# Four of the 24 adaLN weight chunks computed later, inside the two transpose phases

**Trace summary.** One profiled execution on the slowest core, in us unless ns is written; L12 is line 12 of the kernel. 1 busy time (PEld: TensorE's weight loads), 2 busy tenths in 40 slices (PEclk: granted clock), 3 DMA queues, 4 the chain that ended last, 5 costly groups with the idle time before them and its releaser, 6 DMA issues.

```text
span 8394.5 us, 95514 instructions; the slowest of 8 cores (8216.6 to 8394.5 us)
## 1 busy us (share of the span) xinstructions
PE 6210.3 (74%) x39618; PEld 3297.8 (39%) x39618; DVE 2494.7 (30%) x4167; ACT 769.4 (9%) x1427; POOL 594.6 (7%) x455
## 2 busy tenths in 40 slices
PE   2233322886668699999999819875877999999993
PEld 0011111444446444444444304363664444444441
DVE  0000001322212333343333452212233433433335
ACT  0000001202101200000000021111111000000000
POOL 0000000000000000000000000000000001000000
PEclk7666666998889799999999959987988999999996
DMA  9999998796999599999999938878996999999993
GB/s 160 164 168 165 161 163 125 81 82 58 92 123 90 99 156 142 148 143 143 146 140 148 147 120 83 79 76 84 136 134 88 153 140 147 140 148 147 139 147 118
DMA packets 1244542, 1074.73 MB, mean 128 GB/s; under 512 B 10450, under 2 KB 1108562, under 8 KB 1215186
## 3 DMA queue, kind: packets, MB, share of 16 engines
q0 software_dynamic: 1225392, 944.27, 90.1%
q1 hardware_dynamic: 18724, 124.36, 4.2%
HBM read 1975.09 MB, written 37.75 MB: 240 GB/s over the span
## 4 chain that ended last, share of the span: by engine, by line
PE 66%; another core or an unknown queue 13%; DMA 11%; DVE 5%; ACT 2%; issue 2%; SPq 0%; DVEq 0%; ACTq 0%; POOL 0%; POOLq 0%
PE ps L811 14%; PE ps L764 14%; PE ps L772 14%; PE ps L283 5%; DMA sb_W<-w_in 3%; PE ps L553 3%; PE ps L688 2%; PE ps L424 2%; PE ps L411 2%; PE ps L459 2%; PE ps L690 2%; DMA sb_W<-w_out 2%; PE ps L592 2%; PE ps L768 2%
## 5 line engine op out<-in xcount | busy, mean ns | idle before, releaser
L821 DVE TENSOR_TENSOR sb_big<-sb_big,ps 128x512 f32<-128x512 f32 x1344 | 918.5, 687 | 270.8 <-PE ps L811 270.8
L811 PE MATMUL ps<-sb_W,sb_act 128*128 128x512 bf16 x3200 | 787.2, 379 | 22.6 <-DVE sb_act L800 22.6
L764 PE MATMUL ps<-sb_actT,sb_W 128*128 128x512 bf16 x3456 | 775.5, 381 | 0.0
L772 PE MATMUL ps<-sb_actT,sb_W 128*128 128x512 bf16 x3328 | 742.5, 379 | 0.0
L811 PE MATMUL ps<-sb_Wx,sb_act 128*128 128x512 bf16 x2304 | 598.8, 379 | 22.7 <-DVE sb_act L800 16.9
L283 PE MATMUL ps<-sb_Wx,sb_cT 128*128 128x512 bf16 x960 | 238.6, 411 | 490.5 <-DMA sb_Wx<-w_ada 490.5
L283 PE MATMUL ps<-sb_W,sb_cT 128*128 128x512 bf16 x576 | 154.7, 434 | 497.2 <-DMA sb_Wx<-w_ada 497.2
L772 PE MATMUL ps<-sb_actT,sb_Wx 128*128 128x512 bf16 x2176 | 491.0, 382 | 27.5 <-DMA sb_Wx<-w_up 27.5
L764 PEld LDWEIGHTS ps<-sb_actT,sb_W 128*128 128x128 bf16 x3456 | 338.2, 98 | 419.0 <-issue 5.5
L779 DVE SCALAR_TENSOR_TENSOR sb_g<-ps,sb_fcwt,sb_g 128x511 f32<-128x511 f32 x172 | 128.9, 750 | 1236.2 <-ACT sb_g L776 1236.2
L811 PEld LDWEIGHTS ps<-sb_W,sb_act 128*128 128x128 bf16 x3200 | 311.5, 98 | 405.7 <-issue 33.8
(11 more groups left out here) (172 smaller groups left out, 5552.1 us busy)
## 6 DMA issues: line engine op xcount, KB each, us to landing
sb_W<-w_up POOLq DMA_DIRECT2D x106, 2048.0 KB, 23.8
sb_Wx<-w_up POOLq DMA_DIRECT2D x66, 2048.0 KB, 23.8
sb_W<-w_in POOLq DMA_DIRECT2D x64, 2048.0 KB, 44.3
sb_Wx<-w_ada POOLq DMA_DIRECT2D x60, 2048.0 KB, 77.5
sb_W<-w_down POOLq DMA_DIRECT2D x50, 2048.0 KB, 29.3
sb_W<-w_ada POOLq DMA_DIRECT2D x36, 2048.0 KB, 65.1
sb_Wx<-w_down POOLq DMA_DIRECT2D x36, 2048.0 KB, 26.5
sb_W<-w_out POOLq DMA_DIRECT2D x32, 2048.0 KB, 46.2
```

The source lines that it names most:

```text
L764: tk.group("pe", [(lambda e, k=k: e.matmul(ps[bG][:, 0:512], lhsT=WG[:, k, c2 * 128:(c2 + 1) * 128], rhs=actT[:, k, 0:512], start=(k == 0) ...
L772: tk.group("pe", [(lambda e, k=k: e.matmul(ps[bV][:, 0:512], lhsT=WV[:, k, c2 * 128:(c2 + 1) * 128], rhs=actT[:, k, 0:512], start=(k == 0) ...
L811: tk.group("pe", [(lambda e, k=k: e.matmul(ps[pb][:, 0:512], lhsT=act[aq][:, k, blk * 128:(blk + 1) * 128], rhs=WDs[k // 2][:, k % 2, n * ...
L821: tk.op("dve", lambda e: e.tensor_tensor(out=dst, in0=dst, in1=ps[pb][:, 0:512], op=ALU.add), reads=[("ps", pb), ("acc", blk, n)], writes= ...
```

**Starting point.**

| | before |
|---|---|
| time, median of 2 runs (range) | 8516.91 us (8391.75 to 8642.07) |
| the profiled execution: its time, span of the slowest core | 8395.73 us, 8394.5 us |
| spans of the 8 cores | 8216.6 to 8394.5 us |
| busy: TensorE, VectorE, ScalarE | 74%, 30%, 9% |
| DMA queue of the weights (software): moved, share of 16 engines | 944.27 MB, 90.1% |
| DMA rate in the first six of 40 slices (adaLN) | 160 to 168 GB/s |
| median from issue to landing, 2 MB each: w_ada into an added slot, w_in, w_up | 77.5, 44.3, 23.8 us |

**Reference program.**

```python
mod = (c_act @ w_ada + b_ada).reshape(bsz, 6, 4096)      # c_act = silu(c)
shift_m, scale_m, gate_m = mod[:, 0], mod[:, 1], mod[:, 2]
shift_f, scale_f, gate_f = mod[:, 3], mod[:, 4], mod[:, 5]
h = rms_norm(x, g_mix) * (1 + scale_m) + shift_m
proj = h @ w_in                                          # then conv group and gating group -> y
x = x + gate_m * (y @ w_out)
h = rms_norm(x, g_ffn) * (1 + scale_f) + shift_f
up = h @ w_up                                            # gate | value, conv of width 3, silu
x = x + gate_f * (act @ w_down)
return rms_norm(x, g_final)
```

**Patch.** The chunk's loads and its compute become functions, and chunks 10, 11, 22 and 23 leave the first loop. In the first tile, 10 and 11 are computed after the second and the fifth x block of the first transpose phase, 22 and 23 after the second and the fourth block of the second one. In each of these phases one slot is added to the three, chunk 10 (22) is loaded ahead of the phase, and chunk 11 (23) is loaded once the product of the one before is emitted. The tracker also changes: a bank whose last event is a read by the same engine is no longer waited for by that engine's next read.

```diff
         for w in writes:
             ev = self.lastw.get(w)
-            if ev:
+            if ev and not (ev[0] == own and w in self._soft_now and self.softw.get(w)):
                 add(*ev)
...
+            self.softw[w] = w in self._soft_now
             self.lastw[w] = ev
...
-        w2 = list(writes) + [k for k in reads if isps(k) and k not in writes]
+        soft = [k for k in reads if isps(k) and k not in writes]
+        self._soft_now = set(soft)
+        w2 = list(writes) + soft
...
+        ADA_DEFER = (10, 11, 22, 23)
+
+        def ada_load(n):
+            return [wload([(lambda t: t[:].rearrange("p (k n) -> p k n", k=8),
+                            w_ada[kq * 1024:(kq + 1) * 1024, n * 1024:(n + 1) * 1024].rearrange("(k p) n -> p k n", p=128))])
+                    for kq in range(4)]
+
+        def ada_compute(n, slots, bufs):
...
+                tk.group("pe", [(lambda e, k=k: e.matmul(ps[pb][:, 0:512], lhsT=cT[:, k, :],
+                                                        rhs=W8[k // 8][:, k % 8, half * 512:(half + 1) * 512],
+                                                        start=(k == 0), stop=(k == 31))) for k in range(32)],
+                         reads=[("W", sl) for sl in slots] + ["cT"], writes=[("ps", pb)])
...
             for n in range(24):
...
+                if n in ADA_DEFER:
+                    continue
+                ada_compute(n, ada_load(n), ada_bufs)
...
+                    if tau == 0:
+                        abufs = ada_scope_bufs(sx)
+                        add_slots(sx, 1)
+                        sl_a = ada_load(10)
                     x_prep(0)
                     for blk in range(5):
                         if blk + 1 < 5:
                             x_prep(blk + 1)
                         x_tr(blk)
+                        if tau == 0 and blk == 1:
+                            ada_compute(10, sl_a, abufs)
+                            sl_a = ada_load(11)
+                        if tau == 0 and blk == 4:
+                            ada_compute(11, sl_a, abufs)
                     tk.barrier()
+                    if tau == 0:
+                        drop_slots(1)
...
+                if tau == 0:
+                    abufs2 = ada_scope_bufs(sxm)
+                    add_slots(sxm, 1)
+                    sl_b = ada_load(22)
                 n_prep(0)
                 for blk in range(4):
                     if blk + 1 < 4:
                         n_prep(blk + 1)
                     n_tr(blk)
+                    if tau == 0 and blk == 1:
+                        ada_compute(22, sl_b, abufs2)
+                        sl_b = ada_load(23)
+                if tau == 0:
+                    ada_compute(23, sl_b, abufs2)
```

More of the change, by code:

```diff
@@ L36, in __init__ @@
         self.readers = {}
+        self.softw = {}
+        self._soft_now = set()
     def _collect(self, e, reads, writes):
@@ L75, in _record, with _norm @@
         for w in writes:
+            if w in self._soft_now and self.softw.get(w) and self.lastw.get(w, ("", 0))[0] != n:
+                pass
+            self.softw[w] = w in self._soft_now
             self.lastw[w] = ev
             self.readers[w] = {}
-    @staticmethod
-    def _norm(reads, writes):
+    def _norm(self, reads, writes):
         isps = lambda k: isinstance(k, tuple) and k[0] == "ps"
         r2 = [k for k in reads if not isps(k)]
-        w2 = list(writes) + [k for k in reads if isps(k) and k not in writes]
+        soft = [k for k in reads if isps(k) and k not in writes]
+        self._soft_now = set(soft)
+        w2 = list(writes) + soft
         return r2, w2
@@ L259, in rstd_from @@
             tk.op("dve", lambda e: e.reciprocal(out=out_ap, in_=tmp_ap), reads=[("tmp", wkey)], writes=[wkey])
+        ADA_DEFER = (10, 11, 22, 23)
[4 more added lines that the diff above has]
+        def ada_compute(n, slots, bufs):
+            cT, badat, atmp, gstg = bufs["cT"], bufs["badat"], bufs["atmp"], bufs["gstg"]
+            which, r = divmod(n, 4)
+            W8 = [Wt[sl][:].rearrange("p (k n) -> p k n", k=8) for sl in slots]
+            for half in range(2):
+                c0 = n * 1024 + half * 512
+                r2 = 2 * r + half
+                bi = (2 * n + half) % 2
+                tk.dma("sp", "bada%d" % bi, [(badat[bi][:], bada_bc[:, c0:c0 + 512])], reads=(),
+                       writes=[("bada", bi)])
+                pb = newbank()
+                tk.group("pe", [(lambda e, k=k: e.matmul(ps[pb][:, 0:512], lhsT=cT[:, k, :],
+                                                        rhs=W8[k // 8][:, k % 8, half * 512:(half + 1) * 512],
+                                                        start=(k == 0), stop=(k == 31))) for k in range(32)],
+                         reads=[("W", sl) for sl in slots] + ["cT"], writes=[("ps", pb)])
+                if which in (2, 5):
+                    gi = 0 if which == 2 else 1
+                    tk.op("dve", lambda e: e.tensor_tensor(out=gstg[bi][:], in0=ps[pb][:, 0:512], in1=badat[bi][:],
+                                                           op=ALU.add),
+                          reads=[("ps", pb), ("bada", bi)], writes=[("gstg", bi)])
+                    tk.dma("sp", "gst%d" % bi, [(gsc_d[gi, :, r2 * 512:(r2 + 1) * 512], gstg[bi][:])],
+                           reads=[("gstg", bi)], writes=[("gsc", gi, r2)])
+                else:
+                    vi = {0: 0, 1: 1, 3: 2, 4: 3}[which]
+                    tk.op("dve", lambda e: e.tensor_tensor(out=atmp[bi][:], in0=ps[pb][:, 0:512], in1=badat[bi][:],
+                                                           op=ALU.add),
+                          reads=[("ps", pb), ("bada", bi)], writes=[("atmp", bi)])
+                    a3 = atmp[bi][:].rearrange("p (a b) -> p a b", a=4)
+                    tk.op("dve", lambda e: e.tensor_tensor(out=a3, in0=a3,
+                                                           in1=ident[:].unsqueeze(1).broadcast_to([128, 4, 128]),
+                                                           op=ALU.mult),
+                          reads=[("atmp", bi), "ident"], writes=[("atmp", bi)])
+                    tk.op("dve", lambda e: e.tensor_reduce(out=vecs[:, vi, 4 * r2:4 * r2 + 4], in_=a3, axis=AX.X, op=ALU.add),
+                          reads=[("atmp", bi)], writes=[("vecs", vi, r2)])
@@ new lines, in ada_scope_bufs @@
+        def ada_scope_bufs(stack):
+            cTx = sb("cTx", [128, 32, 128], BF16, stack)
+            bufs = dict(cT=cTx,
+                        badat=[sb("badatx%d" % i, [128, 512], F32, stack) for i in range(2)],
+                        atmp=None,
+                        gstg=[sb("gstgx%d" % i, [128, 512], F32, stack) for i in range(2)])
+            tk.op("dve", lambda e: e.tensor_copy(out=cTx[:], in_=c_act[:].unsqueeze(2).broadcast_to([128, 32, 128])),
+                  reads=["c_act"], writes=["cT"])
+            return bufs
@@ L269, in build_program @@
                   reads=["c_act"], writes=["cT"])
+            ada_bufs = dict(cT=cT, badat=badat, atmp=atmp, gstg=gstg)
             for n in range(24):
[L271 to L305, removed]
```

**Forecast.** The prediction took the adaLN stage, where the change acts, to be bound by its weight stream. Its terms summed as 8392 - 136 + 72 - 30 = 8298, say 8300 us, with a range of 8200 to 8385 us.

**Outcome.** Faster: a run takes 1.1% less time than it did.

| | before | after |
|---|---|---|
| median of all executions (range) | 8782.82 us (8293.36 to 9217.3, 23 runs) | 8406.61 us (8199.81 to 9101.73, 24 runs) |
| ratio after to before | | 0.9889, 95% interval 0.9856 to 0.9923 |
| the profiled execution: time, span of the slowest core | 8395.73 us, 8394.5 us | 8243.12 us, 8241.8 us |
| spans of the 8 cores | 8216.6 to 8394.5 us | 8164.9 to 8241.8 us |

The kernel became 1.1% faster.

What follows compares the result with a forecast made beforehand.

Steps and rivals of the forecast that it cites:

- Four chunks out of the first stage: adaLN stage: taking four w_ada chunks out brings its end forward by 224 us, the last arrival from 1359 to 1135.
- First pair: First transpose phase: chunks 10 and 11 load in series, then w_in; first projection at 1390 instead of 1526, -136 us.
- Second pair: Second transpose phase: chunk 23 lands near 2912, then cold w_up loads; channel stage near 2952 instead of 2880, +72 us.
- -64 us at the channel stage: Start of the channel stage: the forecast's -136 us at the first projection and +72 us after the second transpose phase together.
- Tracking: PSUM reads by one engine: half of 8.09 us a block saved, -30 us in the end; first tile's saving hides behind loads.
- The strongest way to slower: Both phases wait for two chunks in series, later stages run short of weights: 8450 us; slower by over 2%, chance 0.05.
- the level: Whole kernel: the starting time of 8392 us from which the forecast's gains and losses were counted.

**Why the forecast was right in its difference and wrong in its level.**

The main cause of the measured outcome, 1.1% faster, is that adaLN's weight stream is shortened by four chunks of 56 us, and that about two thirds of it is given back by the start of the channel stage, because the second chunk of each transpose phase starts to load only when the first one's product has freed its slots, and lands behind the transposes. Times of stages are medians of cores 0 to 3 in the profiled executions. With one chunk deferred into each phase, and not two, adaLN ended 100 us earlier and the channel stage started 100 us earlier, some 16 of these by the tracking (ratio 0.9879, interval 0.9855 to 0.9903); with two chunks in each, adaLN ended 220 us earlier and the channel stage only 77 (ratio 0.9889, which the runs can't tell from the other). The slots as the reason are read from the traces, and they are not the whole of it: in the second phase the DMA engines were 95% busy until 17 us before chunk 23 was issued. No run gave the second chunk its own slots. With the deferral alone and the old tracking the span was 8193 us, beside 8300 before (over all executions 112 us less than the kernel before on the same chip); with the tracking alone it was 8282 (20 less).

The forecast was 94 us less, from 8392 to 8298, rounded to 8300, with a range of 8200 to 8385 us. Step by step:

- *Four chunks out of the first stage bring its end forward by 224 us.* 220 were measured.
- *First pair, -136 us at the first projection.* The mechanism was right: chunk 11 behind chunk 10, w_in behind chunk 11. The size was off, 178 us were gained, and the misjudged time is that of chunk 10's product. It was forecast to end at 1278, having started 117 us after the last arrival of the first stage or some 10 us later; on the profiled core it started 82 us after it (1213 less 1131) and ended at 1227. Of the 35 us between 117 and 82, 28 are three transfers: a bias load, the gate's store and the first x block followed one another at the stage's end in 52.3 us before and in 23.8 us after (rows in the last section). From there on the terms held: chunk 11's product started 71 us after chunk 10's ended (1298 less 1227; 71 forecast), and the first w_in load was waited for 23 us (25 forecast).
- *Second pair, +72 us, with chunk 23 landing behind chunk 22 and the w_up loads behind chunk 23.* The first wait was there, 35 us of idle TensorE before chunk 23's product, and from the last w_out product to the channel stage 70 us more passed than before (171 beside 101). The second was not: no core waited for a w_up load at the start of the channel stage. The 24 us between chunk 23's product and that stage are the extra token row's statistics and small products, which the sum left out; that they last as long as the w_up load it put there (23.8) is luck. Counted from w_out's first product, 99 us more passed than before on cores 0 to 3, 76 as the median of all eight. The forecast's -64 us at the channel stage became -77, the two misses mostly cancelling.
- *Tracking, -30 us in the second tile.* The reads of a block went from 8.09 to 5.65 us, a saving of 2.4 where half of 8.09 had been assumed; alone it took 18 us off the whole span, 16 of them in the first tile before the channel stage, where the forecast let it hide, and undone on top of the deferral it cost nothing that can be seen.
- *The strongest way to slower, 8450 us, with the stages behind running short of weights for several rounds.* No run showed it: from the first projection to w_out's first product 848 us passed before and 850 after.

The step that failed is the level, the first term of the sum: 8392 us was the shorter of only two runs, the other being 8642.07, and the range of 8200 to 8385 us was drawn as if every execution stood there. The runs showed two groups in its place. Of the 24 executions of the changed kernel 11 took 8199.81 to 8277.16 us, inside the range and below the 8300 forecast, and 13 took 8401.83 to 9101.73; their median, 8406.61, is at the lower edge of the second group. The kernel before took 8293.36 to 9217.3 us, with a median of 8782.82 in 23 runs: one kernel's executions differ by ten times what the change is worth, and 8392 is the longest of its six shortest executions and far below its median.

The difference itself, 1.1% forecast, was 1.1%, and that is luck in part: the first pair gained 42 us more than forecast, the way to the channel stage took 29 more, and what comes behind it gained 17 us where the tracking had been given 30 and seems to have earned little.

**What to carry to other kernels.**

Work that is bound by its loads can be moved under a phase that leaves the DMA engines idle, but only as much as the phase's idle DMA time and free buffers hold: the first chunk of each phase here was nearly free (85 of 98 us kept), the second, which waited for the first one's buffers and, in the first phase, held back the next stage's loads, added nothing that the start of the channel stage shows. Count the gain where the next stage starts, not where the shortened one ends. Where executions of one kernel differ by more than the change is worth, as here, the difference can be forecast from the rows but the time's range has to be taken from the spread of all runs.

**What the runs showed of the hardware that was not expected.**

Two loads and a store on one queue took about twice as long while another queue kept the DMA engines busy. These are rows of the chain of waits at adaLN's end, before (core 4):

```profile
1369.46 15.70 DMA sb_badat<-bada_bc
1386.22 13.14 DMA gsc<-sb_gstg
1399.43 23.41 DMA sb_xt<-x_ext
```

and after (core 0):

```profile
1141.65 7.59 DMA sb_badat<-bada_bc
...
1150.31 5.84 DMA gsc<-sb_gstg
1156.22 10.32 DMA sb_xt<-x_ext
```

Before, three w_in loads stood in the weight queue, which took 69.6% of the 16 engines in the stretch from 1360 to 1425 us; after, chunk 10's fourth load could not start yet, and the weight queue took 22.9% from 1133 to 1170. With the first pair alone deferred the three steps took 7.58, 5.82 and 10.27 us, with the second pair alone 19.67, 13.35 and 23.68 (core 0 in both), so it goes with what stands in the weight queue at that moment. The Trainium skill, page "DMA: Bandwidth & Descriptors", section "Queues, rings and completion order", says that each DMA engine takes turns between the queues it has work for, a packet at a time; the longer transfers agree with that, though no run here isolates the packets.

Reads of PSUM without a wait between them overlap: an ACTIVATE of 128x128 had a median of 477 ns in the changed kernel and 457 before, but sixteen of them took 5.65 us, 353 ns each. Twelve VectorE reads went from 5.71 to 3.92 us. The Trainium skill, page "VectorE: DVE Perf Modes", section "The DRAIN you can't avoid", says of eight copies in a row that they took the same time with a semaphore after each as with one after the last only; here the waits of an engine on its own last read did cost time, and the measurement decides.
